# One layer of a gated mixer and expert block: conditioning in two blocks, query copies ahead of the forget gate, mixedT written by the first mixer

## The edit

The vectors for h are computed in two blocks of four tiles; the second block's rows and sums are twice as wide. Sixteen matmuls on a tile of ones go to the matrix engine once half of the first block's accumulation is done. The transposes of the last two tiles of x come ahead of the second x product, and the query products are issued in another order. ScalarE copies the queries out before it takes the forget gate's Exp and Ln. The first mixer's gated products are written by VectorE straight into `mixedT`; the zero fill and GpSimd's eight additions of that mixer are gone, and the counts of `mixed_r` go down by eight.

```diff
@@ -44,7 +44,7 @@
 ROWS_X = ROW_W + IH
 NX = ROWS_X - ROW_F
 XT_BANKS = [1, 2, 6, 7, 1, 2, 1, 2]
-BLOCKS = ((0, 4), (4, 6), (6, 8))
+BLOCKS = ((0, 4), (4, 8))
 CH0 = 4
 CHN = 16
 RING = 4
@@ -120,7 +120,7 @@
         o_lo = nc.alloc_sbuf_tensor_at("o_lo", [P, 2, S], F32R, offset=arena_at + 92 * 1024)
 
         ada1_w = [part(at, 2 * kb).rearrange("p (k m n) -> p k m n", k=KC, m=2)
-                  for at, kb in ((0, 16), (16, 8), (32, 8))]
+                  for at, kb in ((0, 16), (16, 16))]
 
         w_o = part(16, 32).rearrange("p (s k n) -> p s k n", s=2, k=KC)
 
@@ -269,7 +269,6 @@
         ix_relu = sem("ix_relu")
         ix_acc = sem("ix_acc")
         ix_mask = sem("ix_mask")
-        mixed_zero = sem("mixed_zero")
         topk_step = sem("topk_step")
         topk_done = sem("topk_done")
         bias_r = sem("bias_r")
@@ -392,9 +391,8 @@
                 sp.wait_ge(ada1_s, i + 1)
                 raw_load(i, w_in[:, :, OFF_QI + P * i:OFF_QI + P * i + P])
             sp.wait_ge(ada1_s, KC)
-            for b in (1, 2):
-                for i in range(KC // 2):
-                    ada1_load(b, i)
+            for i in range(KC // 2):
+                ada1_load(1, i)
             sp.dma_start(rows_dram[0:2], a["alibi"][1:3]).then_inc(rows_out, 16)
             sp.dma_start(rows_dram[3], a["alibi"][0]).then_inc(rows_out, 16)
             for j in range(RING):
@@ -403,7 +401,6 @@
             sp.wait_ge(ada1_s, 2 * KC)
             ada_load(2, 0)
             ada_load(2, 1)
-            sp.wait_ge(ada1_s, 3 * KC)
             sp.wait_ge(rows_out, 32)
             row_load(0, 0)
             row_load(0, 1)
@@ -592,6 +589,9 @@
                     mm = pe.matmul(ps[:], qi_lo[i][:, k, :], h_hi[:, k, :], start=False, stop=(k == KC - 1))
                 return mm
 
+            pe.wait_ge(ada1_s, KC // 2)
+            for i in range(16):
+                pe.matmul(banks[0][:, 0:P], ones[:], ones[:], start=True, stop=True)
             ada1_columns(0)
             pe.wait_ge(x_in, 16)
             for k in range(6):
@@ -602,23 +602,17 @@
                 if i == CH0 - 1:
                     ada1_columns(1)
                 qi_product(i, 0)
-            x_product(1)
-            turn_x(6)
-            turn_x(7)
-            for i in range(CH0):
-                if i == CH0 - 1:
-                    ada1_columns(2)
-                qi_product(i, 1)
-            x_product(2).then_inc(pj_full, 1)
-            qi_product(0, 2).then_inc(qi_full, 1)
-            qi_product(1, 2).then_inc(qi_full, 1)
+            for k in (6, 7):
+                turn_x(k)
+            x_product(1).then_inc(pj_full, 1)
+            qi_product(0, 1).then_inc(qi_full, 1)
             pe.wait_ge(pj_free[0], 1)
             for t in range(ST):
                 mm = pe.transpose(pj[1][:, t * NX:t * NX + NX], soft[ROW_F:ROWS_X, 5, t * P:t * P + P],
                                   eye[ROW_F:ROWS_X, ROW_F:ROWS_X])
             mm.then_inc(pj_full, 1)
-            qi_product(2, 2).then_inc(qi_full, 1)
-            qi_product(3, 2).then_inc(qi_full, 1)
+            for i in range(1, CH0):
+                qi_product(i, 1).then_inc(qi_full, 1)
 
             def split_product(ps, slot, ks=range(KC)):
 
@@ -809,7 +803,7 @@
                     mm = pe.matmul(sc_ps[1][:, E * ST:E * ST + E], ones[:], m_sum[:, ST, :], start=True, stop=True)
                 mm.then_inc(count_full, 1)
 
-            pe.wait_ge(mixed_r, KC * MIXERS)
+            pe.wait_ge(mixed_r, KC * (MIXERS - 1))
             for t in range(ST):
                 out_proj(t, 0)
                 if t:
@@ -956,19 +950,19 @@
                 act.wait_ge(raw_in[i], 16)
                 act.activation(qi_hi[i][:], raw[:, i], ACT.Copy).then_inc(hi_r, 1)
             h_block(1)
-            h_block(2)
             high(CH0, 0)
             high(CH0, 1)
             act.wait_ge(pj_full, 1)
             act.activation(x_t, pj[0][0:ROWS_X, :], ACT.Copy).then_inc(pj_free[0], 1)
 
+            for i in range(CH0):
+                act.wait_ge(qi_full, i + 1)
+                act.activation(qiT[:, i, :], banks[4 + i][:], ACT.Copy).then_inc(qi_out, 1)
+
             act.wait_ge(fg_step, 3)
             act.activation(fgs[:, 1, :], fgs[:, 1, :], ACT.Exp, scale=-1.0).then_inc(fg_ln, 1)
             act.wait_ge(fg_ln, 1)
             act.activation(fgs[:, 1, :], fgs[:, 1, :], ACT.Ln, bias=1.0).then_inc(fg_ln, 1)
-            for i in range(CH0):
-                act.wait_ge(qi_full, i + 1)
-                act.activation(qiT[:, i, :], banks[4 + i][:], ACT.Copy).then_inc(qi_out, 1)
             def index_relu(m):
                 w = P * (m // (IH // 2) + 1) + P
                 act.wait_ge(ix_full, m + 1)
@@ -1169,14 +1163,9 @@
                     h_lower(k - 1)
             h_lower(BLOCKS[0][1] - 1)
             ada1_part(1, range(KC))
-            ada1_part(2, range(KC // 2))
             ada1_of(1)
-            h_lower(4)
-            h_lower(5)
-            ada1_part(2, range(KC // 2, KC))
-            ada1_of(2)
-            h_lower(6)
-            h_lower(7)
+            for k in range(4, KC):
+                h_lower(k)
 
             dve.wait_ge(pj_free[0], 1)
             dve.tensor_scalar(fgs[:, 0, :], x_t[ROW_F:ROW_F + HPM, :], b_f, None, ALU.add).then_inc(fg_step, 1)
@@ -1289,10 +1278,14 @@
                     if c % 2 == 0:
                         dve.wait_ge(gates_r, KC // 2 * n + c // 2 + 1)
                     dve.wait_ge(pj_full, base + 17 + c)
+                    if n == 0:
+                        dve.tensor_tensor(mixedT[:, c, :], pj[c % 2][:], gates[:, c, :], ALU.mult).then_inc(pj_free[c % 2], 1)
+                        continue
                     if c >= 2:
-                        dve.wait_ge(mixed_r, KC * n + c - 1)
+                        dve.wait_ge(mixed_r, KC * n - KC + c - 1)
                     dve.tensor_tensor(gated[:, c % 2, :], pj[c % 2][:], gates[:, c, :], ALU.mult).then_inc(pj_free[c % 2], 1)
-                dve.wait_ge(mixed_r, KC * n + KC)
+                if n:
+                    dve.wait_ge(mixed_r, KC * n)
 
             mixer(0)
             for n in range(1, MIXERS):
@@ -1451,7 +1444,7 @@
             dve.wait_ge(post_in, 16 * 8)
             dve.wait_ge(xres_in, 16)
             dve.wait_ge(grow_r, 2)
-            dve.wait_ge(mixed_r, KC * MIXERS)
+            dve.wait_ge(mixed_r, KC * (MIXERS - 1))
 
             link(dve.memset(m_sum[:, 0, :], 0.0))
             for t in range(ST - 1):
@@ -1582,13 +1575,9 @@
                 pool.tensor_tensor(qi_lo[i][:], raw[:, i], qi_hi[i][:].bitcast(F32), ALU.subtract).then_inc(lo_r, 1)
             low(CH0, 0)
             low(CH0 + 1, 1)
-            pool.wait_ge(pj_full, 1)
-            pool.wait_ge(h_lo_r, KC)
-            pool.memset(mixedT[:], 0.0).then_inc(mixed_zero, 1)
-            pool.wait_ge(mixed_zero, 1)
             pool.wait_ge(half_r, 1)
 
-            def mixer(n, indexer):
+            def mixer(n, indexer=False, first=False):
                 half = PJ0 // 2 + PJN // 2 * n
 
                 def table(j):
@@ -1622,16 +1611,18 @@
                     for head in range(HPM):
                         if behind[head] == j:
                             table(head)
-                for c in range(KC):
+                for c in range(0) if first else range(KC):
                     pool.wait_ge(pj_free[c % 2], half + 9 + c // 2)
                     pool.tensor_tensor(mixedT[:, c, :], mixedT[:, c, :], gated[:, c % 2, :], ALU.add).then_inc(mixed_r, 1)
                 if not indexer:
                     low(CHN * n + CH0 + CHN + 1, CHN + 1)
-                pool.wait_ge(mixed_r, KC * n + KC)
-
-            with pool.Fori(0, 3) as n:
-                mixer(n, False)
-            mixer(3, True)
+                if not first:
+                    pool.wait_ge(mixed_r, KC * n)
+
+            mixer(0, first=True)
+            with pool.Fori(1, 3) as n:
+                mixer(n)
+            mixer(3, indexer=True)
 
             def root(t, turn):
                 pool.wait_ge(var_r, ST * turn + t + 1)
```

## The computation

```python
ada = (c @ w_ada[l] + b_ada[l])[:, None, :]
sh1, sc1, g1, sh2, sc2, g2 = jnp.split(ada, N_ADA, axis=-1)
h = x * (1.0 + sc1) + sh1
proj = h @ w_in[l]
q, k, v, qi, ki, wi, fl = jnp.split(proj, split_at, axis=-1)
o_a = _dsa_attention(..., qi, ki, wi, slopes[0])      # qi, ki, wi choose 128 keys per query
...
o_d = _forgetting_attention(..., fl + b_forget[l])    # cumsum(log_sigmoid(.)) as a bias
for m, o in enumerate((o_a, o_b, o_c, o_d)):
    gate = jax.nn.sigmoid(h @ w_merge_gate[l, m])
    term = gate * (o @ w_branch[l, m])
    mixed = term if mixed is None else mixed + term
y = mixed @ w_out[l]
x = _layer_norm(DN_ALPHA * x + g1 * y, ...)           # then 16 experts, top 2, second norm
```

## The kernel as it stood

| | before |
|---|---|
| time, median of 3 runs | 990.61 us (989.63 to 990.8) |
| the profiled execution's own time | 989.75 us |
| its span | 987.7 us |
| matrix engine busy | 879.8 us (89%) |
| VectorE, ScalarE, GpSimd busy | 568.0, 436.7, 325.9 us |
| mean granted clock of the matrix engine | 0.952 |

### One profiled run, no edit

One profiled execution on the slowest core, in us unless ns is written; L12 is line 12 of the kernel. 1 busy time (PEld: TensorE's weight loads), 2 busy tenths in 40 slices (PEclk: granted clock), 3 DMA queues, 4 the chain that ended last, 5 costly groups with the idle time before them and its releaser, 6 DMA issues.

```text
span 987.7 us, 11562 instructions
## 1 busy us (share of the span) xinstructions
PE 879.8 (89%) x4047; PEld 643.1 (65%) x4047; DVE 568.0 (58%) x958; ACT 436.7 (44%) x710; POOL 325.9 (33%) x191
## 2 busy tenths in 40 slices
PE   2879999999999999999999994299999999999950
PEld 2657777887778777887775553166776776676620
DVE  4756545395447536454344556547666675766527
ACT  1333454425452445335460120566667567666311
POOL 0435244672548452854633102600000000000066
PEclk9999999999999999999999996599999999999975
DMA  8925255264643555337555609469999999999352
GB/s 295 323 103 196 88 174 200 86 180 154 214 155 106 159 197 166 116 86 245 171 193 176 255 1 332 158 233 370 380 393 381 378 393 379 387 380 361 115 183 107
DMA packets 136240, 221.50 MB, mean 224 GB/s; under 512 B 8864, under 2 KB 74740, under 8 KB 135944
## 3 DMA queue, kind: packets, MB, share of 16 engines
q1 hardware_dynamic: 129144, 195.83, 58.0%
q10 hardware_dynamic: 4752, 16.78, 4.3%
q0 software_dynamic: 2304, 8.39, 2.3%
HBM read 206.01 MB, written 23.15 MB: 232 GB/s over the span
## 4 chain that ended last, share of the span: by engine, by line
PE 61%; DVE 12%; issue 10%; POOL 8%; ACT 4%; SPq 3%; DMA 2%; POOLq 0%; DVEq 0%; ACTq 0%
PE bank L898 11%; PE bank L774 6%; PE sc_both L870 6%; PE sc_both L872 6%; PE sc_both L871 6%; PE bank L626 4%; PE bank L628 4%; PE bank L627 4%; DVE arena L1231 2%; POOL arena L1605 2%; DVE best L1229 2%; POOL wlo L1578 2%; PE bank L718 2%; PE bank L860 2%; PE bank L747 1%
## 5 line engine op out<-in xcount | busy, mean ns | idle before, releaser
L1578 POOL TENSOR_TENSOR wlo<-arena,whi 128x1024 fp32r<-128x1024 f32 x64 | 153.4, 2400 | 221.0 <-ACT whi L952 221.0
L626 PE MATMUL bank<-h_hi,whi 128*128 128x512 f32 x448 | 180.8, 403 | 3.1 <-POOL wlo L1578 2.1
L628 PE MATMUL bank<-h_hi,wlo 128*128 128x512 f32 x448 | 175.4, 391 | 0.0
L627 PE MATMUL bank<-h_lo,whi 128*128 128x512 f32 x448 | 175.2, 391 | 0.0
L898 PE MATMUL bank<-arena,bc 128*128 128x512 f32 x256 | 114.3, 600 | 0.8 <-DVE bc L1490 0.8
L1672 POOL DMA_INDIRECT arena<-y_slots,slot_i x8 | 7.7, 957 | 303.7 <-DMA y_slots<-soft 301.9
L872 PE MATMUL sc_both<-w_lo,hs_hi 128*128 128x512 f32 x256 | 101.1, 395 | 0.0
L626 PEld LDWEIGHTS bank<-h_hi,whi 128*128 128x128 f32 x448 | 84.5, 189 | 25.0 <-issue 6.9
L628 PEld LDWEIGHTS bank<-h_hi,wlo 128*128 128x128 f32 x448 | 84.4, 188 | 18.2
L627 PEld LDWEIGHTS bank<-h_lo,whi 128*128 128x128 f32 x448 | 84.7, 189 | 16.0
L1053 ACT ACTIVATE w_hi_u<-arena 128x1024 fp32r<-128x1024 f32 x64 | 62.5, 1048 | 70.8 <-PE sc_both L872 64.0
(11 more groups left out here) (201 smaller groups left out, 1561.1 us busy)
## 6 DMA issues: line engine op xcount, KB each, us to landing
arena<-in_w_exp_gate SPq DMA_DIRECT2D x16, 2048.0 KB, 10.8
arena<-in_w_exp_up SPq DMA_DIRECT2D x16, 2048.0 KB, 10.3
arena<-in_w_exp_down SPq DMA_DIRECT2D x16, 2048.0 KB, 10.2
arena<-in_w_ada SPq DMA_DIRECT2D x40, 512.0 KB, 5.0
arena<-in_w_merge_gate SPq DMA_DIRECT2D x32, 512.0 KB, 3.9
arena<-in_w_in SPq DMA_DIRECT2D x28, 512.0 KB, 4.2
arena<-row_bias SPq DMA_DIRECT2D x16, 640.0 KB, 5.4
x_slots<-in_x SPq DMA_DIRECT2D x16, 512.0 KB, 5.3
```

The source lines that it names most:

```text
L626: pe.matmul(ps[:], whi[:, slot, k, :], h_hi[:, k, :], start=(k == 0), stop=False)
L627: pe.matmul(ps[:], whi[:, slot, k, :], h_lo[:, k, :], start=False, stop=False)
L628: mm = pe.matmul(ps[:], wlo[:, slot, k, :], h_hi[:, k, :], start=False, stop=(k == KC - 1))
L1578: pool.tensor_tensor(wlo[:, slot], raw[:, slot], whi[:, slot].bitcast(F32), ALU.subtract).then_inc(lo_r, 1)
```

## On the chip

About level: a run takes 0.32% less time than it did.

The changed kernel takes 986.6 us (median of 7 runs, 984.1 to 987.86) against 989.87 us (7 runs, 987.88 to 990.8): ratio 0.9968, interval 0.9957 to 0.9979. It is 3.3 us faster, where 6.6 were forecast (from 990.6 to 984.0). The profiled execution took 986.03 us, its span is 983.8 us.

What follows compares the result with a forecast made beforehand. Before 79 us, the matrix engine's waits for conditioning vectors and at the indexer's first product decide the time. Terms -7.3 + 0.8 - 0.2 = -6.7 gave 983.9 us; predicted 984.0, range 981.3 to 987.0.

Steps and rivals of the forecast that it cites:

- Size of the pause: At the indexer's first product, between 65.5 and 79 us: a 5.16 us wait and slow matmuls behind it, 7.3 us less.
- What removes it: On ScalarE: query copies stand behind the forget gate's functions; without the resulting pause the stretch takes 7.3 us less.
- The start of the mixer: Conditioning: sums end at 46.0, h tiles at 54.8, matmuls at 66.3 instead of 65.5 us: 0.8 us more.
- What sets the second block: Conditioning's second block: it waits for its transfers, so the warm-up that shortens the first columns was given nothing.
- The zero fill: First mixer: writing mixedT directly frees GpSimd of eight additions and a fill; matrix engine hardly waits there: 0.2 us less.
- A slower kernel: Conditioning: eight accumulations at 2.70 us, sum ending at 54, late chunk 4 adding a microsecond: 993 us; chance slower 0.03.

## Review

### Why the prediction was right in direction and gave twice the gain

The outcome: 3.3 us less (ratio 0.9968), where 6.6 was forecast. The main cause is two movements at the start, before the matrix engine is loaded without a break. The first mixer chunk with the indexer's first product shrank from 13.5 to 6.4 us, since the matrix engine no longer waits 5.16 us there for the copies of the queries, and the mixer starts at 69.4 instead of 65.5 us because the conditioning vectors of the last four tiles come in one block. With three blocks and all else of the change the kernel took 982.5 us, ratio 0.9916: the two blocks cost 4 us. The traces bear this out. At the copy of one chunk of weights, at 160.8 us in the kernel before, the changed kernel was 3.2 us ahead, and the same with three blocks 7.4. Of the other variants, the two blocks alone were 2.5 us ahead, the query copies in front alone 1.7, the first mixer writing its result directly alone 2.1, the change without the 16 matmuls on ones 0.9, and the change with shortened sums 5.1. Each lead was the same within 0.1 us from 110 to 175 us: what each edit does, it does before that.

- **Size of the pause: right.** The forecast took 7.3 us from the first chunk (a wait of 5.16 us and slow matmuls behind it). The trace shows 7.1.
- **What removes it: wrong.** The forecast gave all of it to the query copies standing ahead of the forget gate's Exp and Ln. With the two blocks alone, and the copies behind, the indexer waited for nothing either, and the kernel took 986.2 us, ratio 0.9957, no slower than the whole change. With the copies in front alone the pause moved: 987.9 us, ratio 0.9984, and a new wait of 3.95 us near 91 us, on a chunk's low part, which GpSimd makes behind a bias table that needs the masks, and these are issued behind the forget gate's rows. With three blocks, copies in front, no zero fill and the 16 matmuls together, nothing waited, and the kernel gained 7.5 us; that the missing fill is what makes the masks early enough was read from the traces (they are issued at 73.1 instead of 77.6 us; the fill held one operation of the forget gate for 2.9 us, and the chain, that much earlier, also ends ahead of GpSimd's next low part, which had held its last operation for 2.0), not tried alone.
- **The start of the mixer: the step that failed.** The forecast had it 0.8 us later: sums end at 46.0, vectors at 49.1, the four tiles of h at 54.8, then "48 matmuls at 0.23 and 0.5 of small ones", so that the mixer starts at 66.3. It started at 69.4, 3.1 us later than that. The sums ended at 45.9 and the vectors were there at 49.7. The first of these held partly by luck: the rows came at 33.4 us and not at 32.4, which was made up by one slow accumulation (3.23 us) where two had been reckoned at 2.70. The error lies behind: the sum then followed ScalarE, while the matrix engine had been busy without a break since 45.9 us, with work that the sum had left out or priced too low: 3.6 us of column products, 4.3 of a query product behind them, mostly at half the clock, 0.9 of transposes, 3.4 of the x product, and 11.3 of the 48 matmuls with four small ones, together 23.5. ScalarE's tiles ended at 57.1, since two of them waited for those transposes. Before, a stretch of the same length, 97 instructions, started at 43.0 us, behind sums half as wide, and ran at a clock of 0.92 instead of 0.86. That is 2.9 us of later start and 1.0 of slower clock. The second is not firm: in the four kernels with three blocks this stretch took 22.5 to 23.7 us, in the four with two blocks 23.5 to 24.3.
- **What sets the second block: wrong.** The forecast had it wait for its transfers, and so gave the 16 matmuls on ones no value. Its sums do start when the first rows land, at 33.4 us, but then run one behind another without a wait. With the last four cut to 16 columns, so most of these sums left out, the block ended 2.4 us earlier (43.5 us) and the kernel took 981.3 us, ratio 0.9933: VectorE sets its end, and the transfers only from there. And without the 16 matmuls the kernel took 989.3 us, ratio 0.9993: GpSimd's low parts of the query weights end 1.6 us later, VectorE's accumulations start 1.6 us later behind them, and the mixer starts 2.3 us later.
- **The zero fill: undervalued.** The forecast gave it and the eight additions 0.2 us together. With the direct writing alone the kernel took 987.5 us, ratio 0.9973: before, the fill of 3.5 us held a VectorE operation on four partitions, 3.27 us instead of 0.41, that the forget gate, and behind it the copies, waited for. In the changed kernel this lies beside the longer path of the two blocks, and adds nothing that could be measured: the two blocks alone, with the fill in place, took 986.2 us against 986.6 for the whole change.
- **A slower kernel** by a late chunk 4 and all sums at 2.70 us did not come: one accumulation took 3.23 us, the others 1.29. Its other half, transfers that come late because they are issued behind the forget gate's rows, did show, in the masks and not in chunk 4, when the copies in front were the only change.

What stays open: why the clock falls late in some executions and not in others. In the profiled one of the changed kernel two falls of 1.6 us each, near 182 and 513 us, used up the whole lead of 3.2, and it was 4.8 us ahead again at the last expert. Medians over few runs carry this chance, so a difference of a microsecond between variants is not firm.

### What to carry to other kernels

When several chains meet in front of one engine, price each to its own end, and follow the engine that is busy, not the one that feeds it: here the matrix engine had its own 23.5 us of work behind the last sums. A pause has a length only against what runs beside it; delaying the engine removes the pause without any repair of its cause, and removing the cause shows the next chain, here the masks. So test the parts of a change one at a time and also the change with one part taken out: alone the query copies in front, the two blocks and the direct writing gave ratios of 0.9984, 0.9957 and 0.9973, together 0.9968, and without the costly part, the two blocks, 0.9916.

### What the runs showed of the hardware

- A GpSimd fill holds VectorE. A `TENSOR_SCALAR` of 4x512 took 3.27 us beside a memset of 3.5 us and 0.41 without it; a wide accumulation took 3.23 us beside GpSimd's subtractions and 1.29 alone. The Trainium skill, page "SBUF — State Buffer", section "Who interferes with whom", says that VectorE and GpSimd share one pair of ports under an exclusive lock, and that, for the kinds of operation that need it, the one that comes second blocks fully. The traces agree: the fill ended at 68.54 us and the held operation at 68.83, the subtractions at 36.43 us and the held accumulation at 37.52, each less than the operation's own length later.
- Rows of 2 KB came in at 380 to 393 GB/s between 31 and 40 us, where rows of 1 KB had come at 346 to 350. With the short sums, the last of the second block's 4 MB landed at 42.9 us.
- The granted clock also fell where the matrix engine was never idle: at 182 us in the changed kernel, behind column products of one column each, after 6.0 us busy of 6.0 at a clock of 1.00. In the kernel before the same products, at 183.2 us, were followed by no fall. Times of one kernel spread in two groups: 986.0 to 986.5 us with a mean granted clock of 0.953 to 0.955, and 989.0 to 991.1 us with 0.949 to 0.953, for the kernel without the 16 matmuls.
- Sixteen matmuls on ones, 6.3 us long, ahead of the first column products let these take 1.84 us instead of 3.55, and four transposes behind them 0.60 instead of 1.06. The column products began at 19.3 instead of 18.7 us for it.
